# Scoring and routing the first token tile inside the merge stage's query products

## The chip, the cores and the metric

One Trainium2 chip, one of its cores. The metric is the device time of one launch in microseconds. The kernel before took 5115.51 us in the median of 3 runs (5115.48 to 5125.2).

## The reference

One layer over 576 tokens (512 of a prompt, 8 sequences of 8 sampled tokens): an attention branch and a state-space branch, their merge with a layer norm, then a retrieval of single-neuron experts and a second layer norm. The change touches only the last query products of the merge and the retrieval:

```
x = LN1(alpha*x + (sig(ga)*(att @ w_br_att) + sig(gs)*(ssm @ w_br_ssm)) @ w_out)
q = (x @ w_query).reshape(tokens, 8, 2, 128)
s = einsum('thkd,hknd->thkn', q, sub_keys)            # 8 heads, 2 halves, 128 keys each
top_s, top_i = top_k(s, 16)
cand_s = top_s[:, :, 0, :, None] + top_s[:, :, 1, None, :]     # 256 candidates a head
best_s, best_j = top_k(cand_s, 16)                    # 8 x 16 = 128 experts a token
experts = first half's key * 128 + second half's key
gates = softmax(best_s)
act = gelu(einsum('thkd,td->thk', expert_u[experts], x))
out = einsum('thk,thkd->td', gates * act, expert_v[experts])
y = LN2(alpha*x + out)
```

## The kernel before, in words

Four stages run one after the other, each in a block of its own, with a meeting of all engines between them. Programs of the five engines are written out by hand and each runs strictly in its written order; semaphores tie them. TensorE (PE) multiplies, ScalarE (ACT) and VectorE (DVE) work element by element, GpSimd (POOL) issues the gathers and scatters, SyncE (SP) issues the plain loads. The 576 tokens make five tiles: tiles 0 to 3 of 128 tokens, tile 4 of 64.

The merge stage is `front`. Its loop runs over 56 items, each one 1 MB weight block in a ring of three: ACT copies the block to a high part, DVE subtracts to get the low part (`split`), PE multiplies three products of parts. The last 32 items, from number `Q1`, are the query products: 16 query tiles for token tiles 0 and 1 (256 columns), then the same 16 for token tiles 2 to 4 (320 columns). ACT copies each product to `qo`, POOL stores it to the scratch array `qT` in HBM.

The experts' stage is `peer`. It runs two long streams side by side.

- The dense stream. PE multiplies 128 expert tiles (`ut`, 1 MB each, loaded by SP in a ring of six) with the transposed tokens 128 to 511 (`xT`, four loads of 0.75 MB whose rows are 1536 bytes), in `dense`. PE waits for the quarters of `xT` one by one in its first tile. ACT copies each result and stores it.
- The gathered stream. For token tiles 0 and 4, POOL gathers one expert row per token (1 MB a gather, `gather`, 8 KB per partition) into a ring of eight. A gather waits until the row of eight gathers earlier has been used. DVE forms the dot product of each row with the token (`dot`) or adds it (`add`). Between groups of eight rows DVE runs what `hooks(c)` lists.

The order of routing is `ORDER = (0, 4, 1, 2, 3)`. `scores(p)` is PE's, `copy_scores(p)` ACT's, `route(p, part)` DVE's, in six parts and the gates. For tile 0 all of it stands at the beginning of the stage: SP loads half of `qT` and half of the keys `sk`, twice, then the first `ut` tile, `xT` and the second `ut` tile; PE scores, ACT copies, DVE runs six parts of `route(0, part)`, and POOL waits for the end of that (`routed`) before its first gather. For the second of the order (tile 4) PE scores after dense tile 7 (`SCORES_AT = {1: 1, ...}`, counted in groups of eight), and DVE's first part of routing it is due right behind the first eight dot products (`ROUTE_AT = {0: 1, ...}`). DVE waits there for ACT's copy of the scores.

`tl.clear_last` on POOL clears the semaphores of the stage before, about forty, one instruction each, at the start of a stage.

Of the kernel before, what the change touches and what calls it, by code (L numbers as in the profile page):

```python
# [1385 lines left out]

def front(nc, tl, io, dr):

    NTL = D // P
    KA = DA // P  # L1390
    W = KT * P
    RW = 3
    M1, M2, O1, Q1 = 0, NTL // 2, NTL // 2 + NTL, NTL // 2 + 3 * NTL
    ITEMS = Q1 + 2 * NTL
# [3 lines left out]
    with ExitStack() as ctx:  # L1398
# [3 lines left out]
        def over(*named):  # L1402

            with ExitStack() as c:
                return [place(c, *one) for one in named]

        xa, = over(("f_xa", [P, KA, T]))
        qo, = over(("f_qo", [P, 4, NX1]))
# [55 lines left out]
        tok_stored = tl.pool_sem("f_tok_stored")  # L1464
        turned_stored = [tl.pool_sem(f"f_turned_stored{j}") for j in range(5)]
        rows_of = lambda j: TT[j][1]

# [6 lines left out]
        out_of = lambda i: ((i - O1) // 16, (i - O1) // 4 % 4, (i - O1) % 4)  # L1474
        TURN_AT = {i: [i - (O1 + 20)] for i in range(O1 + 20, O1 + 28)}
        TURN_AT.update({Q1 + 7 + u: [8 + 2 * u, 9 + 2 * u] for u in range(6)})

        with nc.Block() as block:
            @block.sync
            def _(sp):  # L1480
# [35 lines left out]
                for i in range(RW, ITEMS):  # L1516
                    load_item(i)
                    if i <= M2:
                        load_gate(2 * i - 2)
                        load_gate(2 * i - 1)  # L1520
                    elif i <= O1:
                        load_gate(NTL + i - 1 - M2)
                    if i == O1 + 3:
                        sp.wait_ge(mixed, 2 * NTL)
                        for b, name in enumerate(("ln1_g", "ln1_b")):
                            sp.dma_start(gb[:, b, :], io[name].to_broadcast([P, D])).then_inc(gb_in, 16)

            @block.tensor
            def _(pe):
# [52 lines left out]
                def query(i):  # L1582
# [15 lines left out]
                    last.then_inc(item_done, 1)  # L1598

                for i in range(ITEMS):  # L1600
# [12 lines left out]
                    for m in TURN_AT.get(i, ()):  # L1613
                        turn(m)

            @block.scalar
            def _(act):
# [59 lines left out]
                def copy_query(m):  # L1677
                    lo, hi = COLS[m // NTL]
                    act.wait_ge(item_done, Q1 + m + 1)
                    if m >= 4:  # L1680
                        act.wait_ge(q_stored[m % 4], 16 * (m // 4))
                    nc.scalar.copy(qo[:, m % 4, 0:hi - lo], acc[:, m % 4, 0:hi - lo]).then_inc(q_out, 1)

# [4 lines left out]
                for i in range(ITEMS):  # L1688
# [33 lines left out]
                    if i in (Q1 + 9, Q1 + 11, Q1 + 13):  # L1722
                        x1_hi(2 + (i - Q1 - 9) // 2)
                copy_query(2 * NTL - 1)

            @block.vector
            def _(dve):
# [85 lines left out]
                def x1_lo(j):  # L1813
# [4 lines left out]
                                    ALU.subtract).then_inc(x1_split, 1)  # L1818

                split_xa(0)  # L1820
# [89 lines left out]

def peer(nc, tl, io, dr):

# [20 lines left out]
    with ExitStack() as ctx:  # L1933
        sb = lambda n, s, d=F32: ctx.enter_context(nc.sbuf_tensor(n, s, d))

        def over(*named):

            with ExitStack() as c:
                return [c.enter_context(nc.sbuf_tensor(n, sh, d)) for n, sh, d in named]

        qt = sb("i_qt", [P, S, P])
        sk, s1 = over(("i_sk", [P, S, NK], F32), ("i_s1", [P, S, NK], F32))
        hb = sb("i_hb", [P, 2, 2, NV])
# [7 lines left out]
        sum3 = sb("i_sum3", [P, D])  # L1951
        ei = sb("i_ei", [P, 5, PICKS], I32)
        hx = sb("i_hx", [P, 5, PICKS], I32)
        gt = sb("i_gt", [P, 5, PICKS])
        ed = sb("i_ed", [P, 2, PICKS])
        gd = sb("i_gd", [P, 2, PICKS])
        hs = sb("i_hs", [P, 3, PICKS])
        cf = sb("i_cf", [P, 3, PICKS])
        sm = sb("i_sm", [P, 2, PH])
        iota = sb("i_iota", [P, TOPK])  # L1960
        tcol = sb("i_tcol", [P, 3])
# [6 lines left out]
        x1 = sb("i_x1", [P, 2, D])  # L1968
        junk = sb("i_junk", [P, 512])
        st = sb("i_st", [P, 5, 10])  # L1970
# [14 lines left out]
        x1_in = [tl.sem(f"i_x1_in{k}") for k in range(2)]  # L1985
        q_first = [tl.sem(f"i_q_first{k}") for k in range(2)]
        xT_in = [tl.sem(f"i_xT_in{k}") for k in range(4)]
# [42 lines left out]
        with nc.Block() as block:  # L2030
            @block.sync
            def _(sp):
                for half in range(2):
                    ks = slice(8 * half, 8 * half + 8)
                    sp.dma_start(qt[:, ks, :], dr["qT"][ks, :, 0:P].rearrange("k p n -> p k n")).then_inc(q_first[half], 16)
                    sp.dma_start(sk[:, ks, :], io["keysT"][:, ks, :]).then_inc(q_first[half], 16)
                for e in range(2):
                    sp.dma_start(ut[:, e, :], io["u_tiles"][e].rearrange("p k n -> p (k n)")).then_inc(ut_in[e], 16)
                    if e == 0:
                        for q in range(4):  # L2040
                            ks = slice(4 * q, 4 * q + 4)
                            sp.dma_start(xT[:, ks, :], dr["x1T"][ks, :, P:4 * P].rearrange("k p n -> p k n")).then_inc(xT_in[q], 16)
                sp.dma_start(iota[:, :], io["iota16"]).then_inc(const_in, 16)
                sp.dma_start(tcol[:, :], io["tcol"]).then_inc(const_in, 16)
                sp.dma_start(x1[:, 0, :], dr["x1"][0:P, :]).then_inc(x1_in[0], 16)
                for e in range(2, RU):
                    sp.dma_start(ut[:, e, :], io["u_tiles"][e].rearrange("p k n -> p (k n)")).then_inc(ut_in[e], 16)

                def keys(p):
                    j, n = ORDER[p], rows_of(ORDER[p])  # L2050
                    sp.wait_ge(scored, 2 * p)
                    sp.dma_start(qt[:, :, 0:n], dr["qT"][:, :, j * P:j * P + n].rearrange("k p n -> p k n")).then_inc(q_in, 16)
# [19 lines left out]
                def tiles(lo, hi):  # L2072
                    for e in range(max(8 * lo, RU), 8 * hi):
                        if e == NE - 6:
                            sp.wait_ge(routed, 5)
                            sp.wait_ge(placed, 16 * 2 * PICKS)
# [49 lines left out]
            def _(pe):  # L2126
                pe.sem_inc(e_done, 4)

                def scores(p):
                    n = rows_of(ORDER[p])  # L2130
                    if p:
                        pe.wait_ge(q_in, 16 * p)
                    for half in range(2):
                        if p == 0:
                            pe.wait_ge(q_first[half], 32)
                        pe.wait_ge(s_copied, 2 * p + half)
                        for i in range(8):
# [14 lines left out]
                def dense_v(e):  # L2152
                    n, r = e // 2, e % 2
                    if e == 0:
                        pe.wait_ge(s_copied, 10)
                        pe.wait_ge(h_out, NE + 2)
# [15 lines left out]

                scores(0)
                edges = [0] + [SCORES_AT[p] for p in range(1, 5)] + [16]
# [8 lines left out]
            def _(act):  # L2183
                act.sem_inc(h_out, 2)

                def copy_scores(p):
                    n = rows_of(ORDER[p])
                    act.wait_ge(routed, p)
                    for half in range(2):
                        act.wait_ge(scored, 2 * p + half + 1)  # L2190
                        nc.scalar.copy(s1[0:n, 8 * half:8 * half + 8, :].rearrange("p a b -> p (a b)"),
                                       p_s[0:n, :, :].rearrange("p a n -> p (a n)")).then_inc(s_copied, 1)

                def gate(p):
                    j, n = ORDER[p], rows_of(ORDER[p])
                    act.wait_ge(best, p + 1)
                    nc.scalar.activation(gt[0:n, j, :], gt[0:n, j, :], ACT.Exp).then_inc(gate_e, 1)
# [44 lines left out]

                copy_scores(0)
                for r in range(16):
# [50 lines left out]
            def _(dve):  # L2295
# [40 lines left out]
                def route(p, part):  # L2336
# [3 lines left out]
                    if part == 0:  # L2340
                        dve.wait_ge(s_copied, 2 * p + 1)
                        top16(n, lambda i: s1[0:n, i, :], 0, 8, tv, ti)
                    if part == 1:
                        dve.wait_ge(s_copied, 2 * p + 2)
                        top16(n, lambda i: s1[0:n, i, :], 8, 16, tv, ti)
# [12 lines left out]
                    if part == 4:  # L2358
                        if p == 0:
                            dve.wait_ge(const_in, 32)  # L2360
                        one_half(n, 0)
# [128 lines left out]

                for part in range(6):
                    route(0, part)
                residual(0, 16)
# [65 lines left out]
            def _(pool):  # L2559
# [42 lines left out]
                pool.wait_ge(routed, 5)  # L2602
                for m in range(4):
# [19 lines left out]
def build(nc, io, dr):  # L2623
# [5 lines left out]
    with ExitStack() as both:  # L2629
        early = Early(nc, tl, both)  # L2630
        for stage in (project_and_prompt, mamba_and_samples):
            tl.run(stage, io, dr, early)
    for stage in (front, peer):
        tl.run(stage, io, dr)
    tl.close()
# [91 lines left out]
```

## Time and profile before

| | us |
|---|---|
| median of 3 runs | 5115.51 |
| profiled execution | 5117.3 |
| its span, first to last instruction | 5115.6 |
| PE busy | 4730.2 |
| VectorE busy | 3153.4 |
| GpSimd busy | 1562.3 |
| ScalarE busy | 1242.9 |

Times of a row are microseconds from the start of the span. The merge stage's last instructions end near 2809, the experts' stage begins at 2814.66 and lasts to the end. Busy time says how long an engine worked, not whether the end waited for it; for that the chain of waits is read, which goes back from the last instruction to what released each step. In a row of the timeline the brackets hold the time for which the engine stood still before it, and what ended it.

### The profile page before, as it was taken

The numbers are of one execution on the slowest core, as the hardware profiler recorded it, in microseconds if no ns is written. First come the engines' busy times: TensorE is split into PE (matmuls) and PEld (weight loads), VectorE is DVE, ScalarE is ACT, GpSimd is POOL, SyncE is SP. The second block draws the span as 40 slices with busy tenths as digits, with TensorE's granted clock in tenths as the row PEclk, the third lists the DMA queues.
The fourth block names the chain that finished last, engine by engine and source line by source line (L and its number), as shares of the span: only waits on it lengthen the run. The fifth ranks groups of instructions, "written<-read, shape, count | busy, mean of one in ns | idle before, by whom it ended". The sixth has DMA issues, their size and how long they took to land. (4 is left out here: it accounts for less than half of the span.)

```text
span 5115.6 us, 68058 instructions
## 1 busy us (share of the span) xinstructions
PE 4730.2 (92%) x27237; PEld 3799.5 (74%) x27237; DVE 3153.4 (62%) x4952; ACT 1242.9 (24%) x1530; POOL 1562.3 (31%) x1385
## 2 busy tenths in 40 slices
PE   8999999999978887999999999999999918899997
PEld 7999999999966555998799555555555505677776
DVE  2323443334336666433453798889878986898987
ACT  2212323223222222322353000000000002443443
POOL 0110000000014444000010122236665564687860
PEclk9999999999988888999999999999999959999998
DMA  5543333233339997525564899999999998999995
GB/s 191 199 143 111 105 105 104 99 108 105 105 133 334 351 354 281 188 105 181 167 215 158 340 418 418 421 385 383 402 392 405 395 385 351 402 409 408 407 411 206
DMA packets 350374, 1378.61 MB, mean 269 GB/s; under 512 B 87508, under 2 KB 132852, under 8 KB 224616
## 3 DMA queue, kind: packets, MB, share of 16 engines
q0 software_dynamic: 138464, 727.19, 35.6%
q1 hardware_dynamic: 180824, 614.92, 32.8%
q10 hardware_dynamic: 30768, 32.11, 1.9%
q8 instruction: 218, 3.57, 0.3%
q14 instruction: 100, 0.82, 0.0%
HBM read 1278.63 MB, written 111.66 MB: 272 GB/s over the span
## 5 line engine op out<-in xcount | busy, mean ns | idle before, releaser
L2149 PE MATMUL i_ps<-i_xT,i_ut 128*128 128x384 f32 x4096 | 1324.0, 487 | 106.6 <-DMA i_ut<-in_u_tiles 106.6
L2149 PEld LDWEIGHTS i_ps<-i_xT,i_ut 128*128 128x128 f32 x4096 | 778.8, 190 | 649.4 <-issue 109.0
L300 PE MATMUL a_acc<-a_xh,a_wh 128*128 128x288 f32 x3104 | 672.2, 298 | 18.8 <-DVE a_xl L526 13.7
L300 PE MATMUL a_acc<-a_xh,a_wl 128*128 128x288 f32 x3104 | 665.0, 296 | 0.0
L300 PE MATMUL a_acc<-a_xl,a_wh 128*128 128x288 f32 x3104 | 664.7, 296 | 0.0
L2562 POOL DMA_INDIRECT i_row<-in_expert_v,i_ei x320 | 477.5, 1492 | 246.4 <-DVE i_sum L2397 102.2
L2397 DVE SCALAR_TENSOR_TENSOR i_ps<-i_row,i_cf,i_ps 128x2048 f32<-128x2048 f32 x190 | 447.4, 2355 | 122.7 <-DMA i_row<-in_expert_v,i_ei 112.3
L300 PEld LDWEIGHTS a_acc<-a_xh,a_wh 128*128 128x128 f32 x3104 | 499.2, 189 | 30.3 <-issue 28.1
L300 PEld LDWEIGHTS a_acc<-a_xl,a_wh 128*128 128x128 f32 x3104 | 500.7, 189 | 0.0
L300 PEld LDWEIGHTS a_acc<-a_xh,a_wl 128*128 128x128 f32 x3104 | 500.4, 189 | 0.0
L2388 DVE CUSTOM_DVE_ANT_0 i_row<-i_row,i_ps 128x2048 f32<-128x2048 f32 x192 | 430.5, 2284 | 80.3 <-DMA i_row<-in_expert_u,i_ei 77.8
L536 DVE COPY a_out<-a_acc 128x288 f32<-128x288 f32 x97 | 44.4, 457 | 609.5 <-PE a_acc L300 609.4
L530 DVE TENSOR_TENSOR a_wl<-a_w,a_wh 128x2048 fp32r<-128x2048 f32 x105 | 240.5, 2291 | 274.8 <-ACT a_wh L399 159.8
L2204 ACT COPY i_ho<-i_ps 128x384 f32<-128x384 f32 x128 | 61.3, 479 | 1340.8 <-PE i_ps L2149 1340.8
L2166 PE MATMUL i_ps<-i_vh,i_gh 128*128 128x512 f32 x1024 | 290.5, 406 | 65.2 <-DVE i_vl L2415 50.8
L1735 DVE TENSOR_TENSOR f_wl<-f_w,f_wh 128x1024 fp32r<-128x1024 f32 x176 | 207.6, 1221 | 222.9 <-ACT f_wh L1623 221.4
L2575 POOL DMA_INDIRECT tmp_Wd<-i_gd,i_hx x256 | 257.0, 1004 | 237.0 <-DMA tmp_Wd<-i_gd,i_hx 162.8
L2415 DVE TENSOR_TENSOR i_vl<-i_ut,i_vh 128x2048 fp32r<-128x2048 f32 x128 | 293.5, 2293 | 57.9 <-ACT i_vh L2227 51.8
L2562 POOL DMA_INDIRECT i_row<-in_expert_u,i_ei x192 | 183.2, 954 | 465.7 <-DVE i_hs L2388 347.6
L2227 ACT CAST i_vh<-i_ut 128x2048 fp32r<-128x2048 f32 x128 | 244.3, 1909 | 326.4 <-PE i_ps L2166 321.7
L2397 DVE SCALAR_TENSOR_TENSOR i_sum<-i_row,i_cf,i_sum 128x2048 f32<-128x2048 f32 x127 | 297.9, 2346 | 1.7
L2166 PE MATMUL i_ps<-i_vl,i_gh 128*128 128x512 f32 x1024 | 288.0, 404 | 0.0
(341 smaller groups left out, 7342.0 us busy)
## 6 DMA issues: line engine op xcount, KB each, us to landing
i_ut<-in_u_tiles SPq DMA_DIRECT2D x128, 1024.0 KB, 9.5
i_ut<-in_expert_v SPq DMA_DIRECT2D x128, 1024.0 KB, 13.1
a_w<-in_w_in SPq DMA_DIRECT2D x97, 1024.0 KB, 5.1
f_w<-in_w_out SPq DMA_DIRECT2D x32, 1024.0 KB, 5.0
f_w<-in_w_query SPq DMA_DIRECT2D x32, 1024.0 KB, 5.2
tmp_Ha<-i_ho ACTq DMA_DIRECT2D x128, 192.0 KB, 9.1
tmp_uT<-a_out POOLq DMA_DIRECT2D x65, 288.0 KB, 2.3
tmp_Wd<-in_zeros SPq DMA_DIRECT2D x16, 1024.0 KB, 7.4
```

Of the source, the lines that this page charges most:

```text
L300: last = nc.tensor.matmul(acc[:, 2 * slot + h, 0:HALF], weights[:, wslot, k * P:(k + 1) * P], x[:, k, h * HALF:(h + 1) * HALF], start=(k = ...
L530: v.tensor_tensor(wl[:, it % 2, :], w[:, it % RING, :], wh[:, it % 2, :], ALU.subtract).then_inc(w_split, 1)
L1735: last = v.tensor_tensor(wl[:, i % RW, part], w[:, i % RW, part], wh[:, i % 2, part], ALU.subtract)
L2149: last = nc.tensor.matmul(p_h[:, e % 2, 0:ND], ut[:, e % RU, k * P:(k + 1) * P], xT[:, k, :], start=(k == 0), stop=(k == KT - 1))
L2166: last = nc.tensor.matmul(ps[:, 4 * i + c, :], g[:, n % 2, r, cols], v[:, e % 2, 512 * c:512 * c + 512], start=(e == 0 and t == 0), stop=( ...
L2204: nc.scalar.copy(ho[:, m, :], p_h[:, e % 2, 0:ND]).then_inc(h_out, 1)
L2227: nc.scalar.copy(vh[:, e % 2, :], ut[:, (e + 2) % RV, :]).then_inc(vh_out, 1)
L2388: v.tensor_tensor_reduce(row[:, m % R, :], row[:, m % R, :], acc, 1.0, 0.0, ALU.mult, ALU.add, hs[:, SLOT[j], k:k + 1]).then_inc(row_used, 1)
L2397: v.scalar_tensor_tensor(sums[j], row[:, m % R, :], cf[:, SLOT[j], k:k + 1], sums[j], ALU.mult, ALU.add).then_inc(row_used, 1)
L2415: v.tensor_tensor(vl[:, e % 2, :], ut[:, (e + 2) % RV, :], vh[:, e % 2, :], ALU.subtract).then_inc(vl_out, 1)
L2562: pool.indirect_dma_start(row[:, m % R, :], None, table, bass.IndirectOffsetOnAxis(index, axis=0)).then_inc(row_in[m % R], 16)
L2575: pool.indirect_dma_start(w_flat, bass.IndirectOffsetOnAxis(hx[:, DENSE[i], k:k + 1], axis=0), gd[:, i, k:k + 1], None).then_inc(placed, 16)
```

## The change

Scoring and routing of token tile 0 move from the beginning of `peer` into the second half of the query products of `front`.

- ACT keeps the first 128 columns of each of the first 16 query products in `qt` beside the copy to `qo`, with a drain.
- SP loads the keys once, inside the weight loads (`i == Q1 + 4`), and the small `iota` at `Q1 + 20`.
- PE runs `scores(0)` behind item `Q1 + 14` and `scores(1)` behind item `Q1 + 17`, eight products each; ACT copies them to `s1` one item later.
- DVE runs the former six parts of routing in fourteen pieces, one behind the `split` of each item from `Q1 + 17` to `Q1 + 30`.
- The keys, the expert numbers, the best scores and `iota` stay in SBUF for `peer` (`kept`).
- In `peer` the loads of `qT` and keys for tile 0, its scores, copies, and routing are gone. SP begins with the token rows `x1`, then the first `ut` tile, `xT`, the second. POOL gathers at once. All counts of the semaphores `scored`, `s_copied`, `routed`, `best` are lower by what tile 0 gave. `SCORES_AT`, `ROUTE_AT` and the order of `hooks` are unchanged.

```diff
+                    if i == Q1 + 4:
+                        sp.wait_ge(item_done, Q1)
+                        sp.dma_start(sk[:, :, :], io["keysT"]).then_inc(keys_in, 16)
...
+                def scores(half):
+                    pe.wait_ge(q_out, 8 * half + 8)
...
+                    for h in range(8):
+                        last = nc.tensor.matmul(acc[:, 4 + h // 4, (h % 4) * NK:(h % 4 + 1) * NK], qt[:, 8 * half + h, :],
+                                                sk[:, 8 * half + h, :], start=True, stop=True)
...
+                    if m < NTL:
+                        nc.scalar.copy(qt[:, m, :], acc[:, m % 4, 0:P])
+                    nc.scalar.copy(qo[:, m % 4, 0:hi - lo], acc[:, m % 4, 0:hi - lo])
+                    act.drain().then_inc(q_out, 1)
...
+                def route_first(piece):
...
+                    if piece < 6:
+                        half, part = piece // 3, piece % 3
+                        if part == 0:
+                            dve.wait_ge(s_copied, half + 1)
+                        for step in ((0, 1), (2, 3), (4,))[part]:
+                            top(step, head, 8 * half, 8 * half + 8, tv, ti)
...
+                    if 0 <= i - ROUTE_FROM < 14:
+                        route_first(i - ROUTE_FROM)
...
-                for half in range(2):
-                    ks = slice(8 * half, 8 * half + 8)
-                    sp.dma_start(qt[:, ks, :], dr["qT"][ks, :, 0:P].rearrange("k p n -> p k n")).then_inc(q_first[half], 16)
-                    sp.dma_start(sk[:, ks, :], io["keysT"][:, ks, :]).then_inc(q_first[half], 16)
+                sp.dma_start(x1[:, 0, :], dr["x1"][0:P, :]).then_inc(x1_in[0], 16)
...
-                scores(0)
...
-                copy_scores(0)
...
                     if part == 0:
-                        dve.wait_ge(s_copied, 2 * p + 1)
+                        dve.wait_ge(s_copied, 2 * p - 1)
...
-                for part in range(6):
-                    route(0, part)
                 residual(0, 16)
...
-                pool.wait_ge(routed, 1)
                 for k in range(PICKS):
                     gather(k, io["expert_u"], ei[:, 0, k:k + 1])
```

## Rows read from the trace of the kernel before

**Rows 1.** Busy time by stretch: PE, PEld, DVE, ACT, POOL, clock, DMA share, GB/s.

```profile
2815.00:2830.00 15.00, 7.77 (x33) 7.41 (x34) 3.94 (x26) 1.20 (x2) 0.00 (x0) 0.50 0.96 330
...
2850.00:2885.00 35.00, 35.00 (x110) 20.56 (x109) 32.36 (x76) 1.92 (x4) 2.48 (x3) 1.00 0.63 194
3000.00:3100.00 100.00, 98.84 (x328) 59.64 (x327) 87.68 (x105) 7.12 (x13) 26.31 (x28) 1.00 1.02 421
4100.00:4200.00 100.00, 9.65 (x30) 5.33 (x29) 83.73 (x40) 0.48 (x1) 69.68 (x73) 0.57 0.97 385
```

**Rows 2.** Chain of waits, 2780 to 2960: start, duration, what.

```profile
2820.98 3.80 PE i_ps L2138 x16
...
2881.91 1.01 POOL i_row L2562
...
2883.22 0.98 POOL i_row L2562
```

**Rows 3.** Timeline of ACT, 2800 to 2930.

```profile
2840.38 0.48 ACT L2204 COPY i_ho<-i_ps 128x384 f32<-128x384 f32 x1 [9.55 <-PE i_ps L2149]
...
2912.62 0.48 ACT L2204 COPY i_ho<-i_ps 128x384 f32<-128x384 f32 x1 [9.84 <-PE i_ps L2149]
...
2914.99 0.99 ACT L2191 COPY i_s<-i_ps 64x1024 f32<-64x1024 f32 x1
```

**Rows 4.** Timeline of DVE, 2878 to 3010.

```profile
2890.87 2.29 DVE L2388 CUSTOM_DVE_ANT_0 i_row<-i_row,i_ps 128x2048 f32<-128x2048 f32 x1 [6.85 <-DMA i_row<-in_expert_u,i_ei]
...
2916.70 1.64 DVE L2302 MAX8 i_tv<-i_s 64x8 f32<-64x128 f32 x8
...
2926.91 2.29 DVE L2388 CUSTOM_DVE_ANT_0 i_row<-i_row,i_ps 128x2048 f32<-128x2048 f32 x1
...
2942.37 2.28 DVE L2388 CUSTOM_DVE_ANT_0 i_row<-i_row,i_ps 128x2048 f32<-128x2048 f32 x1
```

**Rows 5.** Timeline of DVE in the last query products, 2660 to 2760.

```profile
2710.31 2.36 DVE L1735 TENSOR_TENSOR f_wl<-f_w,f_wh 128x1024 fp32r<-128x1024 f32 x2 [4.69 <-ACT f_wh L1623]
2717.34 2.36 DVE L1735 TENSOR_TENSOR f_wl<-f_w,f_wh 128x1024 fp32r<-128x1024 f32 x2 [4.67 <-ACT f_wh L1623]
```

**Rows 6.** Timeline of PE at full clock, 3080 to 3095.

```profile
3083.15 1.95 PE L2138 MATMUL i_ps<-i_sk,i_qt 128*128 128x128 f32 x16
```

**Rows 7.** Groups by shape, 2824 to 2882: count, busy us, mean ns.

```profile
L2331 DVE TENSOR_TENSOR i_s<-i_s,i_tf 128x2048 f32<-128x2048 f32 x2 | 4.6, 2292 | 0.1
...
L2314 DVE FIND_INDEX8 i_ti<-i_tv,i_s 128x8 uint32<-128x128 f32 x16 | 4.3, 284 | 0.1
```

**Rows 8.** Timeline of SP's DMA issues, 2790 to 2960.

```profile
2814.66 0.38 SPq L2035 DMA_DIRECT2D i_qt<-tmp_qT  x1
...
2818.03 7.30 SPq L2042 DMA_DIRECT2D i_xT<-tmp_x1T  x4
```

**Rows 9.** Timeline of PE at the stage's start, 2826 to 2860.

```profile
2829.56 30.77 PE L2149 MATMUL i_ps<-i_xT,i_ut 128*128 128x384 f32 x94
```

**Rows 10.** Busy time by stretch, as in rows 1, around the first loads.

```profile
2814.60:2816.00 1.40, 0.00 (x0) 0.00 (x0) 0.00 (x0) 0.00 (x0) 0.00 (x0) 0.50 0.08 18
2816.00:2818.00 2.00, 0.00 (x0) 0.00 (x0) 0.00 (x0) 0.00 (x0) 0.00 (x0) 0.50 0.94 256
...
2830.00:2832.00 2.00, 2.00 (x7) 1.14 (x6) 2.00 (x15) 0.82 (x1) 0.00 (x0) 0.97 1.06 372
```

**Rows 11.** DMA queues, 2887 to 2890: packets, MB, share of 16 engines.

```profile
q0 software_dynamic: 171, 1.27, 101.2%
```

**Rows 12.** DMA queues, 2826 to 2832, when `xT` loads alone.

```profile
q1 hardware_dynamic: 1504, 2.24, 106.7%
```

**Rows 13.** DMA queues, 3110 to 3158, behind a `qT` load.

```profile
q0 software_dynamic: 2243, 16.28, 81.8%
q1 hardware_dynamic: 2257, 2.54, 14.8%
```

**Rows 14.** Line L2052, the loads of `qT` for token tiles 4, 1, 2, 3.

```profile
DMA to landing us min/median/max: 21.7/49.5/50.7
```

More of the change, by code:

```diff
@@ L1384, in _, with front @@
                         new_scores(g + 1)
-def front(nc, tl, io, dr):
+class Kept:
+    pass
+def front(nc, tl, io, dr, kept):
     NTL = D // P
@@ L1598, in query @@
                     last.then_inc(item_done, 1)
+                def scores(half):
+                    pe.wait_ge(q_out, 8 * half + 8)
+                    if half == 0:
+                        pe.wait_ge(keys_in, 16)
+                    else:
+                        pe.wait_ge(s_copied, 1)
+                    for h in range(8):
+                        last = nc.tensor.matmul(acc[:, 4 + h // 4, (h % 4) * NK:(h % 4 + 1) * NK], qt[:, 8 * half + h, :],
+                                                sk[:, 8 * half + h, :], start=True, stop=True)
+                    last.then_inc(scored, 1)
                 for i in range(ITEMS):
@@ L1614, in _ @@
                         turn(m)
+                    if i in SCORES_AT:
+                        scores(SCORES_AT.index(i))
             @block.scalar
@@ L1818, in x1_lo, with top @@
                                     ALU.subtract).then_inc(x1_split, 1)
+                def top(step, src, lo, hi, vals, idx):
+                    for i in range(lo, hi):
+                        if step == 0:
+                            v.max(vals[:, i, 0:8], src(i))
+                        if step == 1:
+                            v.max_index(idx[:, i, 0:8], vals[:, i, 0:8], src(i))
+                        if step == 2:
+                            v.match_replace(src(i), vals[:, i, 0:8], src(i), LOW)
+                        if step == 3:
+                            v.max(vals[:, i, 8:16], src(i))
+                        if step == 4:
+                            v.max_index(idx[:, i, 8:16], vals[:, i, 8:16], src(i))
+                    dve.drain()
@@ new lines, in numbers @@
+                def numbers(half, step):
+                    four = [P, PH, TOPK, TOPK]
+                    eq = s1[:, :, :].rearrange("p (h k) (a b) -> p h (k a) b", k=2, b=TOPK)
+                    if step == 0:
+                        v.tensor_scalar(ba[:, :, :], bi[:, :, :], (4, 15)[half], None, (ALU.logical_shift_right, ALU.bitwise_and)[half])
+                        dve.drain()
+                        v.tensor_copy(bf[:, half, :, :], ba[:, :, :])
+                        dve.drain()
+                        v.tensor_tensor(eq, iota[:, :].unsqueeze(1).unsqueeze(1).to_broadcast(four),
+                                        bf[:, half, :, :].unsqueeze(3).to_broadcast(four), ALU.is_equal)
+                    if step == 1:
+                        tfh = tf[:, :, :].rearrange("p (h k) a -> p h k a", k=2)[:, :, half, :]
+                        v.tensor_tensor(eq, eq, tfh.unsqueeze(2).to_broadcast(four), ALU.mult)
+                        dve.drain()
+                        v.tensor_reduce(ex[:, half, :], eq.rearrange("p h k a -> p (h k) a"), AX, ALU.add)
+                    dve.drain()
@@ new lines, in route_first @@
+                def route_first(piece):
+                    four = [P, PH, TOPK, TOPK]
+                    head = lambda i: s1[:, i, :]
+                    wide = lambda i: s1[:, 2 * i:2 * i + 2, :].rearrange("p a b -> p (a b)")
+                    if piece < 6:
[4 more added lines that the diff above has]
+                            top(step, head, 8 * half, 8 * half + 8, tv, ti)
+                    if piece == 5:
+                        v.tensor_copy(tf[:, :, :], ti[:, :, :])
+                        pairs = tv[:, :, :].rearrange("p (h k) a -> p h k a", k=2)
+                        v.tensor_tensor(s1[:, :, :].rearrange("p (h k) (a b) -> p h (k a) b", k=2, b=TOPK),
+                                        pairs[:, :, 0, :].unsqueeze(3).to_broadcast(four),
+                                        pairs[:, :, 1, :].unsqueeze(2).to_broadcast(four), ALU.add)
+                        dve.drain()
+                    for step, lo in (((0, 0), (1, 0), (2, 0)), ((3, 0), (4, 0), (0, 4)), ((1, 4), (2, 4), (3, 4)), ((4, 4),)
+                                     )[piece - 6] if 6 <= piece < 10 else ():
+                        top(step, wide, lo, lo + 4, bv, bi)
+                    if piece == 9:
+                        dve.wait_ge(item_done, Q1 + NTL)
+                        dve.wait_ge(iota_in, 16)
+                        v.tensor_tensor(gt[:, 0, :].rearrange("p (h k) -> p h k", h=PH), bv[:, :, :],
+                                        bv[:, :, 0:1].to_broadcast([P, PH, TOPK]), ALU.subtract)
+                    if 9 <= piece < 13:
+                        numbers((piece - 9) // 2, (piece - 9) % 2)
+                    if piece == 13:
+                        v.scalar_tensor_tensor(ef[:, :], ex[:, 0, :], float(NK), ex[:, 1, :], ALU.mult, ALU.add)
+                        dve.drain()
+                        v.tensor_copy(ei[:, 0, :], ef[:, :])
@@ L1985, in peer @@
         x1_in = [tl.sem(f"i_x1_in{k}") for k in range(2)]
-        q_first = [tl.sem(f"i_q_first{k}") for k in range(2)]
         xT_in = [tl.sem(f"i_xT_in{k}") for k in range(4)]
@@ L2632, in build @@
             tl.run(stage, io, dr, early)
+    kept = Kept()
     for stage in (front, peer):
-        tl.run(stage, io, dr)
+        tl.run(stage, io, dr, kept)
     tl.close()
```

71 lines of the change are left out of this document (45 added, 26 removed).

## The prediction

> **What bounds the kernel now.** I read the busy time by stretch first [rows 1]. From 2885 on, the experts' stage is bound by the 16 DMA engines: their share is 1.02 at 421 GB/s with PE and the gathers side by side (3000 to 3100), and still 0.97 when PE has nearly stopped (4100 to 4200, PE 9.65 us busy of 100). So it is the gathered stream and the DVE that consumes it which reach the middle of the stage last, and PE's dense stream runs ahead of it. The reader is to see the hole in front: 2850 to 2885 has a DMA share of only 0.63, because no gather has been issued. The chain of waits [rows 2] says why: PE scores tile 0 at 2820.98, DVE routes it, POOL's first gather comes at 2881.91. That is 67.3 us behind the stage's first load at 2814.66 [rows 8], which I call b below.
>
> The timelines of ACT and DVE [rows 3, 4] then show what the gathered stream meets next. The first dot product is at 2890.87, the eighth ends at 2916.70, and there DVE begins to route token tile 4 (MAX8 on 64 rows). It needs ACT's copy of that tile's scores, which starts at 2914.99 and ends at 2915.98, b + 101.3. So this wait exists already, and it is missed by 0.7 us. It hangs on PE: the copy follows dense tile 7, whose eviction is at 2912.62, and this one follows tile 0's eviction at 2840.38 (b + 25.7) by 72.24 us, seven tiles of 10.32. Behind the routing part, eight dot products run from 2926.91 to 2944.6 at 2.2 us each with no wait [rows 4]; their rows had come in time.
>
> **Part 1, the merge stage.** PE gets two lots of eight products. A lot takes 1.95 us at the full clock [rows 6], in PE's own order, while PE is what the query products wait for: +3.9 us. DVE: in a query product of the second half it splits for 2.36 us and stands still for 4.69 [rows 5], with 7.03 us from one to the next. PE's scores end at 2824.8 [rows 2] and a copy takes 1.0 us [rows 3], so the routing that moves lasted from 2825.8 to POOL's release at 2881.9 [rows 2], some 56 us; now it comes in 14 pieces. 14 x 2.36 + 56 = 89 us go into 14 x 7.03 = 98 us. The pieces are not equal. Sixteen searches at 284 ns and their loads of values make a light piece of about 4 us (eight of MAX8, eight of FIND_INDEX8), while a piece with a 2292 ns pass over 2048 columns and a search over candidates comes to 5.1 [rows 7]. Pieces 5 to 9 are above 4.69 by 0.1 to 0.4, together some 1.5 us late. A split that ends about 3.8 us into a product of 7.03 has 3.2 us to spare, so PE sees none of it: 0, and if my piece costs are 10 per cent low, up to 4 us. ACT's extra copy, its two copies of 1 us and the drains lie in its own idle time: 0. The keys' 1 MB goes into SP's ring behind a weight load that is not late yet: 0, at most 2. The merge stage ends 3.9 us later; range 3 to 10.
>
> **Part 2, what leaves the experts' stage.** 56 us of DVE, 2 MB of loads, 3.8 us of PE (at half clock [rows 2]). The gathers start at b + 3 instead of b + 67. POOL clears some 44 semaphores first. No row shows these; the bounds are 0 and 44 x 0.30 = 13 us, the gap between two gathers [rows 2] being one wait and one issue. I take 3, nearer to the lower end, because that gap holds more than one clear. The first eight gathers go out in 10 us, and a row arrives every 2.5 to 3.1 us, so DVE has its eight dot products done by about b + 35. The eight rows behind them land by about b + 50. Then DVE stands before the routing of tile 4, POOL's ring is full, and both wait for PE to end dense tile 7 and score. All of the 64 us are in front of this wait. So the change is worth exactly what it does to that moment.
>
> **Part 3, when dense tile 7 ends.** Tile 0 needs all four quarters of `xT`. Before, it started at 2829.56, b + 14.9 [rows 9], behind the scoring. Loads begin to move at about b + 1.1 (share 0.08 to 2816, then 0.94 [rows 10]). Now `x1` and the first `ut` tile come first: 2 MB at 421 GB/s [rows 1], 5.0 us or 0.31 us per 8 KB packet and engine, b + 6.1. If `xT` had the engines to itself its 2048 packets of 1536 bytes would take 8 us (1504 in 6 us [rows 12]), 0.064 us per packet and engine. But now the gathers are beside it. Their data moves about 5 us behind the first issue: before, issue at 2881.91, and 2887 to 2890 is already full of it [rows 11]. That is b + 8. So `xT` has 2 us alone, 31 of its 128 packets per engine. For the rest I read what a load with small rows gets beside gathers. From 3110 to 3158 queue q1 passed 2257 packets and q0 2243 [rows 13]: one for one, though a packet of q0 is 7.3 KB and one of q1 1.1 KB. And the four loads of `qT`, each 2048 packets like `xT`, took 49.5 us in the median and 50.7 at most [rows 14] (the shortest, 21.7, I take to be the first, issued before any gather): 49.5 / 128 = 0.387 us per packet and engine. The 97 packets that are left take 37.5 us, and the sixteen rows of gathers hold 128 packets per engine, enough to stand beside all of them. The last quarter lands at about b + 46.6. PE needs 2.6 us for it, or up to 5.2 at half clock: tile 0 is evicted at b + 50.5. The second `ut` tile, behind `xT` in the same queue, still shares with the last gathers: 8 packets per engine, 5 us, b + 51.6. Seven tiles of 10.32, and 1.5 us for a clock that is still at 0.50 when PE starts after standing (it became 0.97 only from 2830 on [rows 10]): tile 7 at b + 125.3. Scores and the first copy 3.4 us as before: b + 128.7, against b + 101.3. That is 27.4 us later. The ends: with gathers moving from the start (no clearing) 8 us more; with the clearing at 13 us `xT` goes through alone, tile 0 starts near b + 9.5, 5.4 us sooner than before.
>
> The Trainium skill (DMA: Bandwidth & Descriptors, Queues, rings and completion order) says the same of turns but not of their size: an engine goes round its queues and drains a whole packet, typically 9 to 17 descriptors, before it changes. If several rows of `xT` went in one turn beside one 8 KB row of a gather, the rest of `xT` would need a third of the turns, which is rival B. The trace's one for one [rows 13] speaks against it.
>
> **Part 4, does the lateness stay?** From this wait on, PE and DVE are both late by the same amount, so every later meeting of the two (the other scores, the last six tiles) keeps its distance. DMA is full behind it [rows 1], DVE is 88 per cent busy, and nothing gives time back. The head start of eight landed rows is worth nothing, since before they came in time too [rows 4]. Nothing is saved later on.
>
> **Sum.** +3.9 + 27.4 = +31.3 us. On the profiled execution (5117.3, its span 5115.6) that makes 5148.6; on the median 5115.5 it makes 5146.8. I say 5147.
>
> **Rivals.**
> A. As above: gathers starve `xT`. 5147, own range 5134 to 5163 (the ends of clearing, 3 to 10 us in the merge stage, the clock).
> B. `xT` gets about three packets for one of a gather: 97 / 3 = 32 turns of 0.31 + 3 x 0.064 = 0.5 us, 16 us, b + 24; tile 0 at b + 28 to 31, +5: 5115.5 + 3.9 + 5 = 5124. For it: 1536 bytes are small. Against it: rows 13.
> C. `xT` is not disturbed at all, since the gathers start late. PE starts 5.4 us sooner: 5115.5 + 3.9 - 5.4 = 5114. Against it: POOL would need more than 10 us of clearing.
> D. The other side, faster: as C, and the seven rows of gathers that are already in before DVE's wait count as DMA time saved in a stage that is bound by DMA, 7 x 2.5 = 17.5 us: 5114 - 17.5 = 5096.5. It decides from the point where PE's tile 7 ends no later than b + 98. For it: the hole of share 0.63. Against it: the eight dot products with no wait, and part 3.
>
> **How the numbers follow.** A 0.66, B 0.15, C 0.1, D 0.09. This kernel's measurement tells about 0.2%, 10 us, from no change. Slower by more than that: A and half of B, 0.73. Within: half of B and C, with 0.01 from elsewhere, 0.18. Faster: 0.09. The range takes A with its own range, B and most of C's side: 5116 to 5163.
>
> **What would show it.** In the changed kernel: the four loads of `xT` land one by one, the last near b + 47, where 8 us would do alone; PE's first dense tile is evicted 50 us and more behind the first load; DVE stands 85 to 95 us before the first MAX8 on 64 rows, released by ACT's copy; that MAX8 is at b + 129; the last product of the merge stage ends 4 us later; DVE's splits show no wait of PE in front. I am wrong if tile 0 is evicted before b + 35, if DVE's wait is under 65 us, or if the time from that MAX8 to the end, some 2199 us before, changes by more than 5.

## The result and the profile after

The changed kernel takes 5141.51 us in the median of 23 runs; the kernel before, in the same series, 5125.2 in 23. The ratio is 1.0035, 95% interval 1.0024 to 1.0046: 18 us slower by the ratio (the two medians themselves differ by 16.3). The forecast was 31 us slower, 5147 us, with a range (5116 to 5163) that holds the time.

All comparisons within a stage are made from b, the first load that SP issues in the experts' stage. b itself was anywhere from 2813 to 2829 in the ten profiles of this study and in the two of the kernels compared, with the same code ahead of the merge stage's last part; so a difference of two spans below some 15 us says nothing, while the same row counted from b repeats well (the last two experiments). In the changed kernel's profile b is 2813.19 and the span 5129.2: the end is at b + 2316.0, before at b + 2301.0.

The line that copies the query products, with its first and last start, first of the kernel before, then of the changed one, gives the price in the merge stage: 204.2 us then, 207.6 now.

```profile
L1682 ACT COPY f_qo<-f_acc x32: 372/402/427, 2603.3 to 2807.5; 128x256 f32<-128x256 f32 x16, 128x320 f32<-128x320 f32 x16
```

```profile
L1721 ACT COPY f_qo<-f_acc x32: 377/404/427, 2598.4 to 2806.0; 128x256 f32<-128x256 f32 x16, 128x320 f32<-128x320 f32 x16
```

The timelines of the changed kernel around the stage's start (of SP, POOL, PE, ACT and DVE in turn: start, duration, instruction, and in brackets how long the engine had stood and for what) answers to [rows 2 to 4, 8, 9]:

```profile
2813.19 0.33 SPq L2143 DMA_DIRECT2D i_x<-tmp_x  x1
...
2816.71 1.01 POOL L2664 DMA_INDIRECT i_row<-in_expert_u,f_ei  x1 [9.47 <-issue]
...
2850.35 0.94 POOL L2664 DMA_INDIRECT i_row<-in_expert_u,f_ei  x1 [2.08 <-DVE i_hs L2492]
2956.57 0.94 POOL L2664 DMA_INDIRECT i_row<-in_expert_u,f_ei  x1 [105.28 <-DVE i_hs L2492]
...
2829.05 4.88 PE L2253 MATMUL i_ps<-i_xT,i_ut 128*128 128x384 f32 x8 [23.13 <-DMA i_xT<-tmp_x1T]
2840.14 4.48 PE L2253 MATMUL i_ps<-i_xT,i_ut 128*128 128x384 f32 x8 [6.20 <-DMA i_xT<-tmp_x1T]
2851.61 5.49 PE L2253 MATMUL i_ps<-i_xT,i_ut 128*128 128x384 f32 x8 [7.00 <-DMA i_xT<-tmp_x1T]
2862.79 77.56 PE L2253 MATMUL i_ps<-i_xT,i_ut 128*128 128x384 f32 x232 [5.69 <-DMA i_xT<-tmp_x1T]
...
2867.92 0.48 ACT L2309 COPY i_ho<-i_ps 128x384 f32<-128x384 f32 x1 [61.53 <-PE i_ps L2253]
...
2942.77 0.99 ACT L2295 COPY i_s<-i_ps 64x1024 f32<-64x1024 f32 x1
...
2826.33 2.29 DVE L2492 CUSTOM_DVE_ANT_0 i_row<-i_row,i_ps 128x2048 f32<-128x2048 f32 x1 [5.91 <-DMA i_row<-in_expert_u,f_ei]
...
2943.79 1.64 DVE L2406 MAX8 i_tv<-i_s 64x8 f32<-64x128 f32 x8 [93.71 <-ACT i_s L2295]
```

The reader sees the whole course. The gathers start at b + 3.5 instead of b + 67, and the first dot product 63 us sooner from b. PE gets the four quarters of `xT` one by one, some 11 us apart, and stands 23 us before the first and 6 to 7 us before each of the others; the first dense tile is evicted at b + 54.7 instead of b + 25.7. Seven tiles later ACT copies tile 4's scores, and DVE, which had been through with its eight rows since b + 37, begins MAX8 at b + 130.6 instead of b + 102.0, after standing 93.7 us. POOL stood 105.3 us with it.

The landing of the `xT` loads, and the two queues from 2825 to 2860 while they land, show why, as [rows 13, 14] did:

```profile
DMA to landing us min/median/max: 14.9/30.8/46.7
```

```profile
q0 software_dynamic: 1600, 11.69, 81.7%
q1 hardware_dynamic: 1608, 2.67, 20.3%
```

1608 packets of the queue that loads `xT` (q1) passed beside 1600 of the gathers' queue (q0). The Trainium skill (DMA: Bandwidth & Descriptors, Queues, rings and completion order) has an engine drain a packet of some 9 to 17 descriptors from one queue before the next; whatever a turn holds, the trace shows equal counts for both queues, so rows of 1536 bytes get about a fifth of the engines' time (20.3 against 81.7).

Busy time by stretch (columns as in rows 1) shows the hole of [rows 1] moved and longer:

```profile
2819.00:2850.00 31.00, 9.36 (x16) 4.71 (x16) 19.70 (x17) 0.00 (x0) 12.19 (x13) 0.61 1.02 410
...
2870.00:2943.00 73.00, 72.25 (x235) 42.84 (x233) 0.00 (x0) 5.09 (x10) 0.00 (x0) 1.00 0.61 207
```

Before, 35 us had a DMA share of 0.63; now 73 us have 0.61, with DVE at 0.

### The profile page after: what moved, and what is told of

Read it like the earlier page. It is cut to its first block and busy times, and to the rows that moved or that the text cites. A ratio compares the mean times of both kernels' runs of the same rounds, so it can differ in the third digit from the quotient of the medians.

```text
span 5129.2 us, 68101 instructions
## 1 busy us (share of the span) xinstructions
PE 4733.1 (92%) x27237; PEld 3793.4 (74%) x27237; DVE 3153.3 (61%) x4952; ACT 1248.3 (24%) x1546; POOL 1551.6 (30%) x1385
## 3 DMA queue, kind: packets, MB, share of 16 engines
q1 hardware_dynamic: 178600, 613.87, 32.8%
## 5 line engine op out<-in xcount | busy, mean ns | idle before, releaser
L2664 POOL DMA_INDIRECT i_row<-in_expert_v,f_ei x320 | 477.2, 1491 | 246.7 <-DVE i_sum L2501 107.8
L2664 POOL DMA_INDIRECT i_row<-in_expert_u,f_ei x192 | 185.0, 964 | 485.5 <-DVE i_hs L2492 430.3
```

The source lines that it names most:

```text
L2664: pool.indirect_dma_start(row[:, m % R, :], None, table, bass.IndirectOffsetOnAxis(index, axis=0)).then_inc(row_in[m % R], 16)
```

## The experiments

The table gives each run's ratio to the kernel before (same chip, same series), and three moments from b in its profile: dense tile 0 evicted, first MAX8 on 64 rows, end of the span.

| kernel | ratio, 95% interval | tile 0 | MAX8 | end |
|---|---|---|---|---|
| before | 1 | 25.7 | 102.0 | 2301.0 |
| before again | one run | 25.2 | 101.4 | 2302.4 |
| changed | 1.0035, 1.0024 to 1.0046 | 54.7 | 130.6 | 2316.0 |
| changed again | 1.0054, 1.0037 to 1.0070 | 55.2 | 130.9 | 2323.1 |
| gathers wait for tile 0 | 0.9993, 0.9983 to 1.0003 | 22.0 | 110.6 | 2297.2 |
| `xT` loaded first | 1.0023, 1.0012 to 1.0034 | 44.7 | 120.3 | 2307.7 |
| all scores later | 1.0164, 1.0144 to 1.0183 | 53.3 | 212.0 | 2382.8 |
| tile 4 routed later | 1.0005, 0.9994 to 1.0017 | 54.6 | 162.3 | 2299.1 |
| both of it | 1.0017, 1.0006 to 1.0029 | 21.9 | 173.0 | 2305.6 |
| tile 4 scored first | 0.9945, 0.9930 to 0.9961 | 63.7 | 37.8 | 2276.7 |
| the same, PE early | 0.9965, 0.9952 to 0.9977 | 32.8 | 68.2 | 2276.6 |
| routed later, third scores earlier | 0.9946, 0.9930 to 0.9961 | 54.1 | 162.6 | 2276.5 |

### The gathers wait for the first dense tile

```
                 tl.clear_last(pool)
+                pool.wait_ge(e_done, 5)
                 for k in range(PICKS):
                     gather(k, io["expert_u"], ei[:, 0, k:k + 1])
```

> The changed kernel, and POOL waits for the end of PE's first dense tile before its first gather. My theory (the gathers take turns with xT, xT holds PE, PE's tile 7 holds DVE): xT has the engines alone, the last quarter lands near b+15, tile 0 is evicted at b+21 instead of b+54.7 (b: the first load of the experts' stage), ACT's copy releases DVE's first MAX8 on 64 rows at b+97 instead of b+130.6. The whole is 30 to 35 us faster than the changed kernel up to that row; with the 7 us that a drained queue gives back there too, the time is 0 to 10 us under the kernel before. Rival 1 (the loss is in the merge stage, or in the DMA engines being busy, wherever the gathers stand): no better than the changed kernel, 15 to 20 us over the kernel before. Rival 2 (the early gathers are worth something after all): slower than the changed kernel.

One wait takes the loss away: 5121.7 us against 5124.23, level with the kernel before and some 20 us under the changed one. Tile 0 is evicted at b + 22.0, as worked out for an undisturbed `xT`. So it is the early gathers that cost, and neither the merge stage nor fuller engines as such. Only MAX8 came at b + 110.6 where b + 97 was expected. PE's timeline of this run names the reason:

```profile
2834.99 63.92 PE L2253 MATMUL i_ps<-i_xT,i_ut 128*128 128x384 f32 x192 [16.91 <-DMA i_xT<-tmp_x1T]
2909.58 22.89 PE L2253 MATMUL i_ps<-i_xT,i_ut 128*128 128x384 f32 x64 [10.68 <-DMA i_ut<-in_u_tiles]
```

PE stood 10.7 us before its seventh tile. That load stands in SP's queue behind the queries of tile 4, 2048 packets of 256 bytes, which now were the ones to meet the gathers: from 2865 to 2900 of this run q1 passed 1638 packets and q0 1626. The same starving, one load later.

### `xT` loaded ahead of `x1` and the first tile

```
+                for q in range(4):
+                    ks = slice(4 * q, 4 * q + 4)
+                    sp.dma_start(xT[:, ks, :], dr["x1T"][ks, :, P:4 * P].rearrange("k p n -> p k n")).then_inc(xT_in[q], 16)
                 sp.dma_start(x1[:, 0, :], dr["x1"][0:P, :]).then_inc(x1_in[0], 16)
                 for e in range(2):
                     sp.dma_start(ut[:, e, :], io["u_tiles"][e].rearrange("p k n -> p (k n)")).then_inc(ut_in[e], 16)
-                    if e == 0:
-                        for q in range(4):
...
```

> The changed kernel, with SP's four loads of xT put ahead of x1 and the first ut tile: the same bytes and the same gathers, another order. Times from b, the stage's first load. Theory P (the two queues take turns packet by packet, so the count of small packets that meets gathers decides): xT has the queue alone from b+1 to b+7.7, some 100 of its 128 packets per engine; the rest takes 25 x 0.387 = 10 us, b+17; then x1 and the first ut tile, 16 large packets per engine in turns with the gathers, 10 us, b+27. Tile 0 is evicted at b+39 instead of b+54.7, the first MAX8 on 64 rows is at b+115 instead of b+130.6, and the time is 10 to 16 us under the changed kernel. The first dot product is later, at b+24 instead of b+13, which costs nothing, as DVE stands later anyway. Theory V (PE needs the same 5 MB before its first tile is through and the engines are full, so the order is no matter): tile 0 at b+52 to b+57 and the time of the changed kernel within 5 us.

The bytes and the gathers are the same, and only the order puts more of `xT`'s small packets ahead of the first gather's data. The landing of the four loads fell from at most 46.7 us to at most 19.6:

```profile
DMA to landing us min/median/max: 4.6/7.6/19.6
```

Tile 0 came 10 us sooner, and so did MAX8; the end was 8.3 us sooner than in the changed kernel's first profile, and the median is 14.7 us under that of the changed kernel in the same series (5133.17 against 5147.85). The count of packets that meet the gathers decides, and not the bytes. But the size at tile 0 fell short: I had it at b + 39 and it came at b + 44.7. The first `ut` tile, which now meets the gathers, let PE begin only at b + 31.2 instead of b + 27, and tile 0 then took 13.5 us up to its eviction, where I had 12.

### Every scoring one group of tiles later

```
-    SCORES_AT = {1: 1, 2: 3, 3: 6, 4: 11}
-    GATE_AT = {0: 1, 1: 3, 2: 5, 3: 8, 4: 14}
+    SCORES_AT = {1: 2, 2: 4, 3: 7, 4: 12}
+    GATE_AT = {0: 1, 1: 4, 2: 6, 3: 9, 4: 15}
```

> The changed kernel, with every scoring in the dense stream one group of eight tiles (82.6 us) later, the gates' exponentials too. So DVE's stand before the routing of tile 4 grows from 94 to 176 us and nothing else. It measures how much of such a stand reaches the end. Theory A (a stand is carried whole, but for a single gift of 6 to 8 us from the drained DMA queues, which the changed kernel has had already): 78 to 84 us over the changed kernel, 95 to 103 over the kernel before. Theory B (about half of any lateness is made up later, as 27 us at the first MAX8 became 13.6 at the end of the profiled runs): 35 to 50 over the changed kernel.

Neither held. The stand grew as it should, to 175.15 us (DVE's timeline of this run):

```profile
3035.07 1.64 DVE L2406 MAX8 i_tv<-i_s 64x8 f32<-64x128 f32 x8 [175.15 <-ACT i_s L2295]
```

The end came 66.8 us behind the changed kernel's (medians 5207.67 and 5141.51: 66), for 81.4 us more at MAX8. The 81 us are whole through all 192 dot products (82 at the last) and are 67 when the sums of the two tiles are done. In between, PE ends all but six of its dense tiles, at about b + 1323 in both kernels, and from then on its loads no longer share the engines with the gathers. The queues of the changed kernel just ahead of that (4060 to 4130), then behind it (4150 to 4220), each 70 us:

```profile
q0 software_dynamic: 3647, 21.66, 77.5%
q1 hardware_dynamic: 384, 2.75, 9.5%
```

```profile
q0 software_dynamic: 4248, 26.29, 94.7%
```

POOL's queue, gathers and scatters together, moves 309 GB/s beside PE's stream and 376 without it. Lateness of DVE alone pushes 81.4 us of gathers from the first kind of time into the second, and by this estimate 81.4 x (1 - 309 / 376) = 14.5 us come back; 14.6 were measured (81.4 - 66.8). That the two agree so closely is luck, since the ends of the changed kernel's two profiles are 7.1 us apart, and no run tests this cause by itself. What the rows show is where the time comes back: between the last dot product and the end of the sums. The changed kernel itself would not get this gift, because there PE is late by the same 29 us as DVE.

### Tile 4 routed behind 40 dot products

```
-    ROUTE_AT = {0: 1, 8: 2, 17: 3, 33: 4}
-    GATES_AT = {6: 0, 8: 1, 15: 2, 24: 3, 43: 4}
+    ROUTE_AT = {4: 1, 10: 2, 17: 3, 33: 4}
+    GATES_AT = {6: 0, 11: 1, 15: 2, 24: 3, 43: 4}
```

> The changed kernel, with the routing of token tile 4 due behind 40 dot products instead of 8 (ROUTE_AT 4 and 10 in place of 0 and 8, its gates at 11). xT is starved as before and PE is as late, tile 0 evicted at b+54. My theory: DVE no longer stands in front of the routing, the gathers run through from b+3, PE's lateness of 28 us costs nothing as it ends some 100 us ahead anyway. The hole of DMA share 0.63 is filled: 12 to 30 us under the kernel before, i.e. 30 to 50 under the changed kernel. Rival 1 (PE's lateness itself costs, at the last six tiles or at other scores): at or over the kernel before. Rival 2 (the stage is bound by DMA and the hole was too small): within 5 us of the kernel before.

The first stand was gone and dot product 128 began 52 us sooner than before, yet the kernel is only level with the one before. My expectation fell. PE's and DVE's timelines of this run show what took the gain:

```profile
2955.56 22.73 PE L2253 MATMUL i_ps<-i_xT,i_ut 128*128 128x384 f32 x64 [29.54 <-DMA i_ut<-in_u_tiles]
...
3404.61 1.65 DVE L2406 MAX8 i_tv<-i_s 128x8 f32<-128x128 f32 x8 [35.10 <-ACT i_s L2295]
```

PE lost 29 us at `xT` and stood 29.5 more before the seventh tile (here the gathers ran without a stop beside tile 4's queries). Tile 7 was evicted at b + 158.5 instead of b + 98.0, and with these 60 us of lateness PE's third scoring came after DVE wanted it. It was the first rival: PE's lateness costs at other scores.

### Both: the gathers wait for tile 0, and tile 4 is routed later

> The changed kernel with both edits of before: POOL waits for the first dense tile, and tile 4 is routed behind 40 dot products (as in the run with the routing later). That run alone filled the hole but then DVE stood 35 us before the third routing, whose scores come from a PE that is 29 us late, and it ended level with the kernel before. My theory: the loss there was this stand. Here PE is not late (tile 0 at b+22), so that stand is 0 to 8 us and the time is 12 to 25 us under the kernel before, though the gathers begin 19 us later. Rival (the gain was lost to the DMA engines being full, wherever DVE stands): level with the kernel before, within 5 us.

Its edit is the first experiment's wait of POOL and the `ROUTE_AT` and `GATES_AT` of the last one. It is slightly slower than the kernel before, so this expectation fell too, though `xT` was not starved. ACT's timeline:

```profile
3146.25 1.01 ACT L2295 COPY i_s<-i_ps 128x1024 f32<-128x1024 f32 x1 [47.71 <-DVEq L2475]
```

There is one buffer for the scores. ACT may fill it for the next tile only when the routing of tile 4 is over, and that had been moved back by 32 dot products. A punctual PE then stood 48.2 us for the copy, and DVE again 35.1 us before the third routing. A late scoring had only moved to where a late routing makes it.

### The third and fourth scoring one group earlier

```
     ROUTE_AT = {4: 1, 10: 2, 17: 3, 33: 4}
-    SCORES_AT = {1: 1, 2: 3, 3: 6, 4: 11}
-    GATE_AT = {0: 1, 1: 3, 2: 5, 3: 8, 4: 14}
+    SCORES_AT = {1: 1, 2: 3, 3: 5, 4: 10}
+    GATE_AT = {0: 1, 1: 3, 2: 5, 3: 7, 4: 13}
```

> The run that routed tile 4 behind 40 dot products, with PE's scoring of the fourth and fifth token tile of the order one group of eight dense tiles earlier (5 and 10 instead of 6 and 11), their exponentials too. The former was level with the kernel before; its trace has PE late by 58 us (29 at xT, 29.5 more before the seventh ut tile, which stands behind tile 4's queries in SP's queue) and DVE standing 35.1 us before the third routing, released by ACT's copy at b+584. My theory now: that one stand took the gain. Here the copy comes at b+502, before DVE gets there near b+549; no stand, the dot products end 30 to 38 us sooner than there, and the time is 18 to 32 us under the kernel before. Rival (stage bound by DMA, what is not lost here is lost later): level with the kernel before within 6 us, the dot products sooner but the end not.

This settles it. PE is as late as in the run with only the routing moved (tile 0 at b + 54.1, its tile 121 within 1.2 us), but DVE stands nowhere for scores. The last dot product began at b + 735 instead of b + 771 there, and the kernel is 0.54% faster than the one before: 5098.82 against 5125.41. The one stand of 35 us had taken the whole gain.

### Tile 4 scored before the first dense tile

```
+                sp.dma_start(qt[:, :, 0:TS], dr["qT"][:, :, 4 * P:4 * P + TS].rearrange("k p n -> p k n")).then_inc(q_in, 16)
                 sp.dma_start(x1[:, 0, :], dr["x1"][0:P, :]).then_inc(x1_in[0], 16)
...
-                keys(1)
...
-    SCORES_AT = {1: 1, 2: 3, 3: 6, 4: 11}
-    GATE_AT = {0: 1, 1: 3, 2: 5, 3: 8, 4: 14}
+    SCORES_AT = {1: 0, 2: 2, 3: 5, 4: 10}
+    GATE_AT = {0: 1, 1: 2, 2: 4, 3: 7, 4: 13}
```

> The changed kernel, with token tile 4's query products loaded first in the experts' stage and scored before the first dense tile, and the other scorings and exponentials one group of eight tiles earlier. xT is starved by the gathers as before. My theory: DVE finds tile 4's scores at its first routing and stands nowhere; PE is late (tile 0 evicted at b+55 to b+60), which costs nothing. 12 to 30 us under the kernel before. If PE's lateness meets DVE at the next routing (behind 72 dot products), a stand of up to 20 us appears there and the gain is 0 to 12. Rival (early gathers are worth nothing in a stage bound by DMA): within 5 us of the kernel before.

The same gain by another way: 0.9945, 5097.12 against 5124.23. DVE's MAX8 on 64 rows follows the eight dot products at once:

```profile
2867.08 1.64 DVE L2406 MAX8 i_tv<-i_s 64x8 f32<-64x128 f32 x8
```

PE's first tile is the latest of all runs here, b + 63.7, and DVE stands for no scores. This version and the one before it beat both kernels of the case.

### The same with PE early and the gathers behind `xT`

```
                 sp.dma_start(x1[:, 0, :], dr["x1"][0:P, :]).then_inc(x1_in[0], 16)
+                for q in range(4):
+                    ks = slice(4 * q, 4 * q + 4)
+                    sp.dma_start(xT[:, ks, :], dr["x1T"][ks, :, P:4 * P].rearrange("k p n -> p k n")).then_inc(xT_in[q], 16)
...
+                pool.wait_ge(xT_in[3], 16)
                 for k in range(PICKS):
```

> The kernel that scores tile 4 first, with x1 and xT loaded right behind tile 4's queries and POOL waiting for xT before its first gather. PE's tile 0 is evicted near b+30 instead of b+63.7, the gathers start at b+16 instead of b+3. Theory C (PE's lateness cost nothing there, since the last six dense tiles are released by the scatters): 0 to 10 us over the run that scored tile 4 first, by the gathers' later start. Rival (PE was the bound by then: its tile 121 was evicted at b+1349, 10 us behind the last scatter): 5 to 15 us under that run.

PE is 31 us earlier at tile 0 and the end is where it was (b + 2276.6 and b + 2276.7); the medians are 5099.39 and 5097.12. The intervals of the two ratios (0.9952 to 0.9977 and 0.9930 to 0.9961) overlap, so whether the gathers' later start costs a few us stays open. The 5 to 15 us of the rival, with PE as the bound, did not come. But the test is not clean: PE stood 21.7 us at the second scoring, so that its tile 121 was only 12.8 us earlier, and the last dot product began 8.9 us later (b + 744.3 against b + 735.4). That PE's lateness cost a few us in the run before is not excluded.

### Both kernels again

> The changed kernel again, beside the runs of this call, and a second profile of it. Both theories: 12 to 20 us over the kernel before. From b, the stage's first load: tile 0 evicted at b+54.7, MAX8 on 64 rows at b+130.6, the end at b+2316, each within 3 us; b itself moves by up to 10 us from run to run with the stages ahead, which the change doesn't touch.

> The kernel before again, for a second profile. From b, the stage's first load: tile 0 evicted at b+25.7, MAX8 on 64 rows at b+102.0, dot product 192 at b+785, the end at b+2301, each within 3 us; b itself within 2813 to 2829, as the stages ahead are the same code in all runs. If b or these rows move more, differences of the profiles of that size say nothing.

The early rows repeat within 0.7 us in both. The ends do not, quite: 1.4 us apart for the kernel before, 7.1 for the changed one. Of its 7.1 some 3 arise in the stretch of sums and the rest behind b + 1540, where no step of the forecast lies. The medians differ too: 5147.85 (4 runs) against 5122.53 in this series, a ratio of 1.0054, some 27 us, where I had expected 12 to 20. Its interval, 1.0037 to 1.0070, overlaps that of the first 23 runs, so the loss is between 12 and 36 us by the two intervals, and 18 by the larger set of runs. For moments from b I take the mean of both profiles below where I say so.

## Why the prediction was right, and where it was off

**The mechanism was right, step by step.** The moment that decides is the release of DVE's routing of tile 4; it hangs on PE's tile 7, tile 7 on tile 0, tile 0 on `xT`, and `xT` takes turns with the gathers. Forecast and measured, from b: the last quarter of `xT` landed b + 46.6, measured 49.6, with PE at work on it at once; tile 0 evicted 50.5, measured 54.7; end of the copy 128.7, measured 130.6, thus 27.4 us late by the forecast and 29.3 in the trace. Of the 4.2 us at tile 0, 3.0 are the later landing and 1.2 the clock: from the landing to the eviction it was 5.1 us instead of 3.9. The first three quarters took 4.5 to 5.5 us instead of 2.6, at a granted clock of 0.61 to 0.65 on average, but that cost nothing, as PE stood before the next one all the same. From there to tile 7's eviction it was 72.5 us (2867.92 to 2940.39), where I had 72.2 and 2.6 for the second `ut` tile and the clock. So two misses, 4.2 too short and 2.4 too long, leave 1.9: that the sum of this part fits so well is partly luck.

**The merge stage.** Forecast +3.9, measured +3.4 (204.2 to 207.6; 208.5 at most in other profiles of the same code). DVE's fourteen pieces reached PE nowhere, as worked out.

**The step that was mis-sized is part 4, "nothing gives time back".** Its term was 0, and I had named a change of more than 5 us from that MAX8 to the end as a sign of being wrong. The sign is there: the changed kernel takes 2185.4 and 2192.1 us in its two profiles, the kernel before 2198.9 and 2201.0. In the means 11 us come back, so 29.0 at MAX8 are 17.9 at the end. I wrote that the head start of eight landed rows was worth nothing, because before they too had come in time [rows 4]. That is true of these eight, but not of what follows. While DVE stands, POOL issues no gather for 105 us, their queue runs empty and the DMA share falls to 0.61; when it starts again, the next gathers and loads meet no backlog. That this is the reason is argued from the rows that follow. The load of queries behind that moment landed in 22.9 us instead of 49.6. In the kernel before, the first dot product behind that MAX8 for which DVE waits is the 32nd:

```profile
3000.65 2.29 DVE L2388 CUSTOM_DVE_ANT_0 i_row<-i_row,i_ps 128x2048 f32<-128x2048 f32 x1 [1.88 <-DMA i_row<-in_expert_u,i_ei]
```

In the changed kernel the first one is the 48th, at 3079.66, 136 us behind MAX8 instead of 84. By dot product 64 the lateness of 29 us at dot product 9 is 22, and by the last, the 192nd, it is 19; of the 11 us, the one that is left is within the spread between two profiles. The size of the first part does not hang on how long DVE stood. From dot product 9 to 64 the two profiles of before take 185.0 and 185.2 us, and the five with a stand of 56, 74, 94, 95 and 175 us take 177.5, 177.0, 178.4, 177.4 and 177.7. The whole gift, to the end, shows in the other runs too: with the gathers waiting for tile 0, 8.9 us at MAX8 became -4.5 at the end (13.4), with `xT` first 18.6 became 6.1 (12.5), both against the mean of the two profiles of before.

**The sum with measured terms**: 3.4 + 29.3 - 11 = 21.7, against 18 by the ratio (interval 12 to 24). The forecast of 5147 us lies 5.5 us from the measured median and looks better than the step of 31 us against 18. That is luck: the 3 runs it started from have a median 9.7 us under that of the 23.

**The rivals.** B (three packets of `xT` for one of a gather) is excluded by 1608 to 1600. C needed more than 10 us before the first gather; it was issued at b + 3.5. D, the faster side, did name something real. A full DMA queue ahead is worth time, but 11 us and not 17.5, and its condition, tile 7 by b + 98, was missed by 29 us. The three versions in which DVE stands for no scores show what the hole was worth: 24 us from b, 23 to 27 by the medians.

## What to carry to other kernels

When work is moved ahead of a phase, follow each consumer to its next wait: here 64 us of head start ran into a wait which had been missed by 0.7 us and which hung on another engine. A load with small rows beside a stream of 8 KB rows costs by its number of packets (0.35 to 0.39 us each per DMA engine here, an estimate from 1608 packets in 35 us on 16 engines and from [rows 14]), so it belongs ahead of that stream, or the one who needs it must be off the path. And when the work behind one wait is moved, everything else that uses the same buffer, and what stands behind it in the order of its engine, has to be moved with it, or the wait comes back at the next place. The two reorderings that failed and the one that worked tell this.

## What was not expected of the hardware

Equal packet counts held at every size seen: 2257 small against 2243 large with rows of 512 bytes [rows 13], 1608 against 1600 with rows of 1536, 1638 against 1626 with rows of 256. An indirect gather has its first data moving 3 to 5 us behind its issue (issued at 2816.71, 6 packets in its queue from 2820 to 2821 and 28 in the next us; in the kernel before issued at 2881.91, none up to 2886), which gave `xT` some free packets; their number decided 10 us when the loads changed places. And a starved PE also worked at about half its speed: while it had 5 us of work in every 11, its granted clock was 0.61 on average, mostly 1.2 instead of 2.4 GHz, and a quarter tile that takes 2.6 us took 4.9.
